# One weight ring that keeps its low parts in the loaded chunks, in a two-layer decoder step

## The chip, the cores and the metric

The program runs on one core of a Trainium2 chip. The metric is the time of one execution on the device in microseconds (us), the median of several executions. Lower is better.

## The reference

One inference step of a two-layer decoder trunk, all in float32, for 256 prompt tokens and 8 x 4 sample tokens (288 token columns in all, D_MODEL 2048, D_FF 5632). For each layer:

```
n  = RMSNorm(x)
h  = n @ w_in                      # (2048, 5632): q, k, v of windowed attention; q, k, v, gate of retention
o  = [ windowed attention with sinks and bias || gated retention with a carried state ]
x  = x + o @ w_o                   # (2048, 2048)
x  = x + (silu(n' @ w_gate) * (n' @ w_up)) @ w_down      # n' = RMSNorm(x); 2 x (2048, 5632), then (5632, 2048)
```

A last RMSNorm follows, and the key and value windows and the retention states are outputs too. Most of the work is the product of 288 token columns with four large weight matrices per layer.

## The kernel before, in words

**Products in three parts.** Every float32 weight w is split into a high part (w_hi, rounded to the type fp32r) and a low part w - w_hi, and every activation likewise (x_hi, x_lo). TensorE forms w_hi·x_hi + w_hi·x_lo + w_lo·x_hi: three matmuls of 128x128 weights with 288 columns for each 128x128 block (lines 1052, 1054 and 1056 of `products`).

**Rounds, chunks and pieces.** The weights are worked off in rounds, 98 per layer. A round multiplies 16 row blocks (k tiles) of 256 weight columns and fills one of the two accumulators `acc[0]` and `acc[1]` in PSUM. It has four chunks of four k tiles (512 KB each), one for each raw slot `raw[0..3]`, and each chunk is two pieces of two k tiles. So a round has eight pieces, numbered j = 0 to 7, piece j lies in slot j // 2, and a piece is 12 matmuls. The layer's rounds are 22 for w_in (6 for k, v and q, then 4 groups of 4 rounds that also carry attention and retention), 8 for w_o, 44 for gate and up, and 24 for w_down. In w_down three rounds make one output pair of 256 columns (44 k tiles), and the third has sizes (4, 4, 2, 2): its chunks 2 and 3 hold two k tiles each, its pieces 4 to 7 one each, so it takes three quarters of a full round. A layer has 8 such pairs.

**Who does what.** SyncE (SP) loads chunks (`load_round`, line 340). ScalarE (ACT) copies a piece of raw into `w_hi` (`split`, line 373). VectorE (DVE) subtracts and writes `w_lo` (`split`, line 685). TensorE (PE) multiplies. `w_hi` and `w_lo` have four buffers each, of one piece; piece j uses buffer j % 4. The semaphores: `raw_loaded[s]` (DMA landed), `hi_ready[q]` (ACT's copy done), `split_ready[q]` (DVE's subtraction done) and `ring_used[q]` (PE has multiplied a piece of that buffer). SP loads into raw slot s as soon as DVE has split the second piece of that slot, piece 2s + 1 of the round before. ACT may overwrite buffer q once PE has multiplied the piece four before.

**Order.** Each engine's program is an order written out by hand. ACT and DVE have splits put in between their other work. Around the end of an output pair of w_down (the last loop of ACT's and DVE's layer) it is, with r the pair's first round:

```
ACT:  split(r + 2, 0, 8, DOWN_ROUNDS[2]); split(r + 3, 0, LEAD + 1)      # LEAD + 1 = 4
      wait x_new; pair_squares; pair_hi;      then split(r + 3, 4, 8)
DVE:  split(r + 2, 0, 8, DOWN_ROUNDS[2]); split(r + 3, 0, LEAD)          # LEAD = 3
      add_to_residual(r + 2); split(r + 3, 3, 4); lo_of_pair;  then split(r + 3, 4, 8)
```

`add_to_residual` (line 977) adds the accumulator to the residual stream `x_res` when PE has finished the pair, and signals `x_new`. ACT's `pair_squares` (line 393) and `pair_hi` (line 385) wait for that, and DVE's `lo_of_pair` (line 697) waits for `pair_hi`. The last pair of a layer goes over into round 0 of the next layer, and after the last layer two chunks and three to four pieces of a round that is never multiplied are still loaded and split.

In the first gate/up rounds, ACT splits pieces 0 to 5 of the second round, then does the norm's square root (line 402, after a table load of its own), DVE takes the reciprocal (line 705) and evacuates the gate (line 740), ACT applies silu (line 645), and only then pieces 6 and 7 are split. GpSimd (POOL) adds squares (line 1360), loads and stores retention states (1 MB each, two loads and two stores per group) and moves caches with DMAs of its own.

Of the kernel before, what the change touches and what calls it, by code (L numbers as in the profile page):

```python
# [27 lines left out]
F32R = mybir.dt.float32r  # L28
# [4 lines left out]
P = 128  # L33
# [17 lines left out]
PAIR = 2 * P  # L51
# [7 lines left out]
PAIRS_PER_ACC = 41  # L59
FULL = (4, 4, 4, 4)  # L60
DOWN_ROUNDS = (FULL, FULL, (4, 4, 2, 2))
CREDIT = 2
X_PIECES = ((0, 2), (2, 4), (4, 8), (8, 12), (12, 16))
LEAD = 3
GLEAD = 6
# [45 lines left out]
def hybrid_trunk(nc, xT, cache_kT, cache_k, cache_v, state, rel_bias, w_in, sinks, sinksT, w_o, gainsT, w_gate_up,  # L111
# [4 lines left out]
    with ExitStack() as ctx:  # L116
        def sb(name, shape, dt=F32):
            return ctx.enter_context(nc.sbuf_tensor(name, shape, dt))

        def sem(name):  # L120
            return ctx.enter_context(nc.semaphore(name))
# [2 lines left out]
        x_res = sb("x_res", [P, KT, T])  # L124
        xg_hi = sb("xg_hi", [P, KT, T], F32R)
        xg_lo = sb("xg_lo", [P, KT, T], F32R)
        raw = [sb(f"raw{s}", [P, 4, PAIR]) for s in range(4)]
        w_hi = [sb(f"w_hi{q}", [P, 2, PAIR], F32R) for q in range(4)]
        w_lo = [sb(f"w_lo{q}", [P, 2, PAIR], F32R) for q in range(4)]
        cst = sb("cst", [P, TABLE_COLS])  # L130
        gains = sb("gains", [P, 2 * DEPTH + 1, KT])
        sink_p = sb("sink_p", [P, DEPTH, HEADS])
# [94 lines left out]
        gains_loaded = sem("gains_loaded")  # L227
        x_loaded = [sem(f"x_loaded{i}") for i in range(len(X_PIECES))]
        raw_loaded = [sem(f"raw_loaded{s}") for s in range(4)]
        hi_ready = [sem(f"hi_ready{q}") for q in range(4)]  # L230
        split_ready = [sem(f"split_ready{q}") for q in range(4)]
        ring_used = [sem(f"ring_used{q}") for q in range(4)]
        acc_read = [sem(f"acc_read{a}") for a in range(2)]
        bank_filled = {b: sem(f"bank_filled{b}") for b in range(4, 8)}
        bank_read = {b: sem(f"bank_read{b}") for b in range(4, 8)}
# [60 lines left out]
        def multiplied(e, r):  # L296


            e.wait_ge(ring_used[3], 2 * r + 3)

        def filled(e, name, layer, group=0):

# [25 lines left out]
        @block.sync  # L328
        def _(sp):
            load_x(sp, 0)  # L330

            def load_round(r, w, layer, n, kt0=0, sizes=FULL, chunks=4):
                kt = kt0
                for s in range(chunks):

                    j = 2 * s + 1
                    sp.wait_ge(split_ready[j % 4], 2 * r + j // 4 + 1)
                    block, t = kt // 4, kt % 4
                    src = w[bass.ds(layer, 1), bass.ds(n, 1), block:block + 1, :, t:t + sizes[s], :]
                    sp.dma_start(raw[s][:, 0:sizes[s], :],  # L340
                                 src.rearrange("l n b p t c -> p (l n b t) c")).then_inc(raw_loaded[s], 16)
                    kt += sizes[s]

            with sp.Fori(0, DEPTH) as layer:
                r0 = layer * ROUNDS
                for n, col in enumerate((IN_K, IN_V)):
                    load_round(r0 + n, w_in, layer, col // PAIR)
                with sp.Fori(0, 4) as i:
                    load_round(r0 + 2 + i, w_in, layer, i)
                with sp.Fori(0, RH) as g:  # L350
                    for n, col in enumerate((IN_QR, IN_KR, IN_VR, IN_GR)):
                        load_round(r0 + 6 + g * 4 + n, w_in, layer, g + col // PAIR)
                with sp.Fori(0, 8) as i:
                    load_round(r0 + R_O + i, w_o, layer, i)
                with sp.Fori(0, FT // 2) as i:
                    load_round(r0 + R_FFN + i * 2, w_gate_up, layer, i)
                    load_round(r0 + R_FFN + i * 2 + 1, w_gate_up, layer, i + FT // 2)
                with sp.Fori(0, 8) as i:
                    for n, sizes in enumerate(DOWN_ROUNDS):
                        load_round(r0 + R_DOWN + i * 3 + n, w_down, layer, i, 16 * n, sizes)  # L360

            load_round(DEPTH * ROUNDS, w_in, 0, 0, chunks=2)
# [3 lines left out]
        def _(act):  # L366
            def split(r, j0, j1, sizes=FULL):

                for j in range(j0, j1):
                    s, q, n = j // 2, j % 4, sizes[j // 2] // 2  # L370
                    act.wait_ge(raw_loaded[s], r * 16 + 16)
                    act.wait_ge(ring_used[q], 2 * r + j // 4 + 1)
                    nc.scalar.activation(w_hi[q][:, 0:n, :], raw[s][:, n * (j % 2):n * (j % 2) + n, :],  # L373
                                         ACT.Copy).then_inc(hi_ready[q], 1)

# [79 lines left out]
            for layer in range(DEPTH):  # L455
# [27 lines left out]
                with act.Fori(0, RH) as g:  # L483
                    done = layer * RH + g
                    r = r0 + 6 + g * 4
# [4 lines left out]
                    for h in range(2):  # L490
                        src = qT[:, 4 * h:4 * h + 4, bass.ds(g * 2 * DT + NP, 2 * DT)]
                        ins = nc.scalar.activation(
                            samp_q[:, 32 * h:32 * h + 32].rearrange("p (b h t) -> p b h t", b=2, h=4),
                            src.rearrange("p h (b t) -> p b h t", b=2), ACT.Copy)
# [61 lines left out]
                    for h in range(2):  # L556
                        ins = nc.scalar.activation(
                            cat_hi[:, 4 * h:4 * h + 4, bass.ds(g * 2 * DT + NP, 2 * DT)].rearrange(
                                "p h (b t) -> p b h t", b=2), samp_heads(h), ACT.Copy)
# [6 lines left out]
                    for b in range(2):  # L566

                        ins = nc.scalar.activation(kr_tok[:, b, :], bank("kr_tok", PAIR, P, PAIR * b), ACT.Copy,
                                                   scale=table("kdecay")[:, bass.ds(g * 2 + b, 1)])
# [26 lines left out]
                    for v in range(2):  # L596
                        filled(act, f"o{v}", layer, g)
                        ins = nc.scalar.activation(rot_tmp[:, v, :], bank(f"o{v}", T), ACT.Square)
# [24 lines left out]
                with act.Fori(0, 4) as i:  # L623
                    for c in range(2):
                        split_on(r0 + R_O + i * 2 + c, GLEAD + 1)
                        n = layer * 16 + i * 2 + c
# [32 lines left out]
                with act.Fori(0, 4) as i:  # L659
                    for c in range(2):  # L660
                        r = r0 + R_DOWN + i * 6 + 3 * c
# [4 lines left out]
                        n = layer * 16 + 8 + i * 2 + c  # L666
# [12 lines left out]
        def _(dve):  # L679
            def split(r, j0, j1, sizes=FULL):  # L680

                for j in range(j0, j1):
                    s, q, n = j // 2, j % 4, sizes[j // 2] // 2
                    dve.wait_ge(hi_ready[q], 2 * r + j // 4 + 1)
                    nc.vector.tensor_tensor(w_lo[q][:, 0:n, :], raw[s][:, n * (j % 2):n * (j % 2) + n, :],  # L685
                                            w_hi[q][:, 0:n, :].bitcast(F32),
                                            ALU.subtract).then_inc(split_ready[q], 1)

# [17 lines left out]
                dve.drain()  # L706


            for q in range(4):
                dve.sem_inc(split_ready[q], CREDIT)  # L710
            for a in range(2):
                dve.sem_inc(acc_read[a], 1)
            for b in (6, 7):
# [21 lines left out]
            for layer in range(DEPTH):  # L735
# [42 lines left out]
                with dve.Fori(0, RH) as g:  # L778
                    done = layer * RH + g
                    r = r0 + 6 + g * 4  # L780
# [83 lines left out]
                    for d in range(2):  # L864
                        ins = nc.vector.tensor_tensor(
                            q_own[:, d, :].rearrange("p (b x) -> p b x", b=DB)[:, :, 0:DT],
                            q_rot[:, d, NP:T].rearrange("p (b t) -> p b t", b=DB),
                            table("qdecay")[:, bass.ds(g * NS, NS)].rearrange("p (b t) -> p b t", b=DB), ALU.mult)
# [19 lines left out]
                    for h in range(2):  # L888
                        where = [x[:, 4 * h:4 * h + 4, bass.ds(g * 2 * DT + NP, 2 * DT)].rearrange(
                            "p h (b t) -> p b h t", b=2) for x in (cat_lo, cat_hi)]  # L890
                        ins = nc.vector.tensor_tensor(
                            where[0], samp_heads(h), where[1].bitcast(F32), ALU.subtract)
# [123 lines left out]
                with dve.Fori(0, 4) as i:  # L1016
                    for c in range(2):
                        r = r0 + R_DOWN + i * 6 + 3 * c
# [16 lines left out]
        def _(pe):  # L1035
            def products(r, a, x_hi, x_lo, kt0=0, kt_x=0, j0=0, j1=8, sizes=FULL, kts=KT, ready=None):

                for j in range(j0, j1):  # L1040
                    s, q, n = j // 2, j % 4, sizes[j // 2] // 2
                    k0 = kt0 + sum(sizes[0:s]) + n * (j % 2)
                    if ready is not None:
                        ready(k0, n)
                    pe.wait_ge(split_ready[q], 2 * r + j // 4 + 1 + CREDIT)
                    for t in range(n):
                        k = k0 + t
                        x = k - kt0 + kt_x
                        for c in range(2):
                            cols = slice(P * c, P * c + P)  # L1050
                            out = acc[a][:, c, :]
                            nc.tensor.matmul(out, w_hi[q][:, t, cols], x_hi[:, x, :], start=(k == 0),  # L1052
                                             stop=False, skip_group_check=True)
                            nc.tensor.matmul(out, w_hi[q][:, t, cols], x_lo[:, x, :], start=False,  # L1054
                                             stop=False, skip_group_check=True)
                            ins = nc.tensor.matmul(out, w_lo[q][:, t, cols], x_hi[:, x, :], start=False,  # L1056
                                                   stop=(k == kts - 1), skip_group_check=True)
                            if t == n - 1 and c == 1:
                                ins.then_inc(ring_used[q], 1)
# [9 lines left out]
                    ins = nc.tensor.matmul(bank(name, T), ones, x, start=(n == 0), stop=(n == len(parts) - 1))  # L1069
                ins.then_inc(bank_filled[BANK_OF[name]], 1)  # L1070

            for q in range(4):
                pe.sem_inc(ring_used[q], 1)
            pe.sem_inc(down_done, 1)

            for layer in range(DEPTH):
# [11 lines left out]
                if layer == 0:  # L1088
# [4 lines left out]
                                     start=True, stop=True)  # L1093
# [29 lines left out]
                with pe.Fori(0, RH) as g:  # L1123
                    done = layer * RH + g
                    r = r0 + 6 + g * 4
# [460 lines left out]
```

## Time and profile before

| | |
|---|---|
| median of 3 runs | 2620.09 us (2619.52 to 2621.95) |
| profiled execution, time | 2618.75 us |
| profiled execution, span | 2617.2 us |
| PE busy | 2587.1 us (99%), 19706 matmuls |
| DVE busy | 1486.0 us (57%) |
| ACT busy | 1251.2 us (48%) |
| POOL busy | 160.8 us (6%) |
| granted TensorE clock | 1.0 of 2.4 GHz (0.997 in the mean) |
| DMA | 458.97 MB, mean 175 GB/s |

The span is what the profiler saw of the program's instructions; the execution's own time is 1.55 us longer. "Busy" of PE counts modelled ends of pipelined matmuls, so that PE shows busy as long as matmuls follow one another.

### The profile page before, as it was taken

What the parts mean: (1) busy time and instruction counts of PE and PEld (TensorE: products, weight loads), DVE (VectorE), ACT (ScalarE), POOL (GpSimd) and SP (SyncE); (2) the same over time, 40 slices, a digit from 0 to 9 for tenths busy, and PEclk for the clock granted to TensorE, in tenths of its full rate; (3) what the DMA queues carried; (4) which work ended last, traced back from release to release, by engine and by line L of the source; (5) the groups of instructions that cost most, each with busy time, mean ns of one, the idle gap of its engine ahead of it and who ended that gap; (6) DMA issues with size and microseconds to landing.
All of it is one profiled execution on the core that took longest, in us unless ns stands there. A gap on an engine that the chain in (4) does not pass through costs nothing.

```text
span 2617.2 us, 53415 instructions
## 1 busy us (share of the span) xinstructions
PE 2587.1 (99%) x19706; PEld 2558.3 (98%) x19706; DVE 1486.0 (57%) x2405; ACT 1251.2 (48%) x2227; POOL 160.8 (6%) x235
## 2 busy tenths in 40 slices
PE   8999999999999999999999999999999999999997
PEld 8999999999999999999999999999999999999997
DVE  6566665555555555555455666665555555554555
ACT  6455555444444444444444555554444444444443
POOL 2211102000000000000020110120000000000000
PEclk9999999999999999999999999999999999999998
DMA  7666655555555555555564666555555555555554
GB/s 243 203 203 202 201 180 182 169 167 164 165 166 163 166 159 168 167 166 161 165 215 149 203 206 196 188 181 168 165 165 164 160 168 164 165 161 163 165 168 141
DMA packets 131389, 458.97 MB, mean 175 GB/s; under 512 B 16357, under 2 KB 18685, under 8 KB 131328
## 3 DMA queue, kind: packets, MB, share of 16 engines
q1 hardware_dynamic: 113328, 404.05, 49.8%
q0 software_dynamic: 14880, 48.39, 6.0%
q10 hardware_dynamic: 3120, 5.71, 0.6%
q8 instruction: 39, 0.64, 0.1%
q14 instruction: 22, 0.18, 0.0%
HBM read 436.18 MB, written 27.54 MB: 177 GB/s over the span
## 4 chain that ended last, share of the span: by engine, by line
PE 64%; issue 32%; DVE 2%; ACT 1%; POOLq 1%; DVEq 0%; DMA 0%; ACTq 0%; SPq 0%
PE ps L1052 20%; PE ps L1054 20%; PE ps L1056 20%; PE ps L1218 1%; PE ps L1277 1%; PE ps L1286 1%; DVE rot_tmp L959 0%; PE ps L1239 0%; DVE w_lo L685 0%; PE ps L1268 0%; POOLq L1361 0%; POOLq L1363 0%; DVE x_res L1030 0%; DVE rstd L705 0%; ACT w_hi L373 0%
## 5 line engine op out<-in xcount | busy, mean ns | idle before, releaser
L685 DVE TENSOR_TENSOR w_lo<-raw,w_hi 128x512 fp32r<-128x512 f32 x1572 | 1057.3, 679 | 874.7 <-ACT w_hi L373 855.2
L373 ACT ACTIVATE w_hi<-raw 128x512 fp32r<-128x512 f32 x1572 | 965.2, 621 | 1106.6 <-PE ps L1056 1101.4
L1052 PE MATMUL ps<-xg_hi,w_hi 128*128 128x288 f32 x4224 | 1264.3, 299 | 12.7 <-DVE w_lo L685 12.4
L1056 PE MATMUL ps<-xg_hi,w_lo 128*128 128x288 f32 x4224 | 1247.3, 295 | 0.0
L1054 PE MATMUL ps<-xg_lo,w_hi 128*128 128x288 f32 x4224 | 1245.4, 295 | 0.0
L1052 PEld LDWEIGHTS ps<-xg_hi,w_hi 128*128 128x128 f32 x4224 | 794.7, 188 | 21.4 <-issue 10.7
L1054 PEld LDWEIGHTS ps<-xg_lo,w_hi 128*128 128x128 f32 x4224 | 793.9, 188 | 0.6
L1056 PEld LDWEIGHTS ps<-xg_hi,w_lo 128*128 128x128 f32 x4224 | 794.3, 188 | 0.0
L1054 PE MATMUL ps<-cat_lo,w_hi 128*128 128x288 f32 x1024 | 303.4, 296 | 0.0
L1056 PE MATMUL ps<-cat_hi,w_lo 128*128 128x288 f32 x1024 | 302.2, 295 | 0.0
L1052 PE MATMUL ps<-cat_hi,w_hi 128*128 128x288 f32 x1024 | 300.8, 294 | 0.0
L1054 PE MATMUL ps<-hid_lo,w_hi 128*128 128x288 f32 x896 | 265.4, 296 | 0.0
L1056 PE MATMUL ps<-hid_hi,w_lo 128*128 128x288 f32 x896 | 264.4, 295 | 0.0
L1052 PE MATMUL ps<-hid_hi,w_hi 128*128 128x288 f32 x896 | 262.8, 293 | 0.0
L1052 PEld LDWEIGHTS ps<-cat_hi,w_hi 128*128 128x128 f32 x1024 | 192.8, 188 | 0.1
L1054 PEld LDWEIGHTS ps<-cat_lo,w_hi 128*128 128x128 f32 x1024 | 192.6, 188 | 0.1
L1056 PEld LDWEIGHTS ps<-cat_hi,w_lo 128*128 128x128 f32 x1024 | 192.5, 188 | 0.0
L1052 PEld LDWEIGHTS ps<-hid_hi,w_hi 128*128 128x128 f32 x896 | 168.8, 188 | 0.0
L1054 PEld LDWEIGHTS ps<-hid_lo,w_hi 128*128 128x128 f32 x896 | 168.5, 188 | 0.0
L1056 PEld LDWEIGHTS ps<-hid_hi,w_lo 128*128 128x128 f32 x896 | 168.4, 188 | 0.0
L1360 POOL TENSOR_TENSOR sq_acc<-sq_acc,pair_tmp 128x288 f32<-128x288 f32 x32 | 25.8, 806 | 1757.7 <-ACT pair_tmp L393 1757.7
L697 DVE SCALAR_TENSOR_TENSOR xg_lo<-x_res,gains,xg_hi (+1 forms) x72 | 52.7, 771 | 43.2 <-ACT xg_hi L385 43.1
(200 smaller groups left out, 1188.4 us busy)
## 6 DMA issues: line engine op xcount, KB each, us to landing
raw<-w_gate_up SPq DMA_DIRECT2D x352, 512.0 KB, 3.6
raw<-w_in SPq DMA_DIRECT2D x178, 512.0 KB, 3.7
raw<-w_down SPq DMA_DIRECT2D x160, 512.0 KB, 3.6
raw<-w_o SPq DMA_DIRECT2D x64, 512.0 KB, 4.0
st<-state POOLq DMA_DIRECT2D x16, 1024.0 KB, 10.1
new_rs<-st POOLq DMA_DIRECT2D x16, 1024.0 KB, 7.5
raw<-w_down SPq DMA_DIRECT2D x32, 256.0 KB, 2.6
yT<-x_res ACTq DMA_DIRECT2D x4, 576.0 KB, 3.1
```

Source lines behind the costliest of these rows:

```text
L373: nc.scalar.activation(w_hi[q][:, 0:n, :], raw[s][:, n * (j % 2):n * (j % 2) + n, :], ACT.Copy).then_inc(hi_ready[q], 1)
L685: nc.vector.tensor_tensor(w_lo[q][:, 0:n, :], raw[s][:, n * (j % 2):n * (j % 2) + n, :], w_hi[q][:, 0:n, :].bitcast(F32), ALU.subtract).th ...
L697: ins = nc.vector.scalar_tensor_tensor(xg_lo[:, bass.ds(t + c, 1), :], x_res[:, bass.ds(t + c, 1), :], gains[:, norm, bass.ds(t + c, 1)], ...
L1052: nc.tensor.matmul(out, w_hi[q][:, t, cols], x_hi[:, x, :], start=(k == 0), stop=False, skip_group_check=True)
L1054: nc.tensor.matmul(out, w_hi[q][:, t, cols], x_lo[:, x, :], start=False, stop=False, skip_group_check=True)
L1056: ins = nc.tensor.matmul(out, w_lo[q][:, t, cols], x_hi[:, x, :], start=False, stop=(k == kts - 1), skip_group_check=True)
L1218: ins = nc.tensor.matmul(bank("state_q", PAIR, NS, 0, NS * j), q_own[:, d, NS * b:NS * b + NS], st[:, 2 * b + d, :], start=(h + d == 0), s ...
L1277: ins = nc.tensor.matmul(bank("ret_st", PAIR, P, PAIR * d), kr_tok[:, b, P * d:P * d + P], vr_tok[:, b, :], start=(b == 0), stop=(b == 1))
L1286: ins = nc.tensor.matmul(bank(f"st{b}", PAIR, P, PAIR * d), k_own[:, b % OWN, P * d:P * d + P], v_stack[:], start=True, stop=True)
L1360: nc.gpsimd.tensor_tensor(sq_acc[:], sq_acc[:], pair_tmp[:, 0, :], ALU.add)
```

## The change

The low part of a piece is written by DVE over the raw piece that it was computed from: `raw_lo[s]` is a view, of type fp32r, of the same bytes as `raw[s]`. The four `w_lo` buffers go, and `w_hi` has eight buffers, one for each piece of a round, so that the memory used is the same and everything behind it keeps its address. TensorE reads the low part out of the raw slot. A raw slot is therefore free only once TensorE has multiplied it: SP waits for `ring_used[2s + 1]` of the round before and no longer for `split_ready`. The `CREDIT` that let the first loads pass is dropped. ACT may overwrite a high buffer once TensorE has multiplied the piece eight before.

```
@@ sizes and tiles
-CREDIT = 2
+        raw0 = nc.sbuf_base
         raw = [sb(f"raw{s}", [P, 4, PAIR]) for s in range(4)]
-        w_hi = [sb(f"w_hi{q}", [P, 2, PAIR], F32R) for q in range(4)]
-        w_lo = [sb(f"w_lo{q}", [P, 2, PAIR], F32R) for q in range(4)]
+        raw_lo = [nc.alloc_sbuf_tensor_at(f"raw_lo{s}", [P, 4, PAIR], F32R, offset=raw0 + s * 4 * PAIR * 4)
+                  for s in range(4)]
+        w_hi = [sb(f"w_hi{q}", [P, 2, PAIR], F32R) for q in range(8)]
...
@@ multiplied(e, r)
-            e.wait_ge(ring_used[3], 2 * r + 3)
+            e.wait_ge(ring_used[7], r + 2)
@@ SP, load_round
-                    sp.wait_ge(split_ready[j % 4], 2 * r + j // 4 + 1)
+                    sp.wait_ge(ring_used[j], r + 1)
@@ ACT, split
-                    s, q, n = j // 2, j % 4, sizes[j // 2] // 2
+                    s, q, n = j // 2, j, sizes[j // 2] // 2
                     act.wait_ge(raw_loaded[s], r * 16 + 16)
-                    act.wait_ge(ring_used[q], 2 * r + j // 4 + 1)
+                    act.wait_ge(ring_used[q], r + 1)
@@ DVE, split
-                    dve.wait_ge(hi_ready[q], 2 * r + j // 4 + 1)
-                    nc.vector.tensor_tensor(w_lo[q][:, 0:n, :], raw[s][:, n * (j % 2):n * (j % 2) + n, :],
+                    dve.wait_ge(hi_ready[q], r + 1)
+                    nc.vector.tensor_tensor(raw_lo[s][:, n * (j % 2):n * (j % 2) + n, :], raw[s][:, n * (j % 2):n * (j % 2) + n, :],
                                             w_hi[q][:, 0:n, :].bitcast(F32),
                                             ALU.subtract).then_inc(split_ready[q], 1)
@@ PE, products
-                    pe.wait_ge(split_ready[q], 2 * r + j // 4 + 1 + CREDIT)
+                    pe.wait_ge(split_ready[q], r + 1)
-                            ins = nc.tensor.matmul(out, w_lo[q][:, t, cols], x_hi[:, x, :], start=False,
+                            ins = nc.tensor.matmul(out, raw_lo[s][:, n * (j % 2) + t, cols], x_hi[:, x, :], start=False,
```

No engine's work changes its order. What changes is which semaphore each step waits for. SP's program at the third round of a w_down pair, before:

```order
L340 ISA [waits split_ready1]
L340 DMA raw<-w_down 128x1024
L340 ISA [waits split_ready3]
L340 DMA raw<-w_down 128x1024
L337 REGISTER_ALU
L340 ISA [waits split_ready1]
L340 DMA raw<-w_down 128x512
L340 ISA [waits split_ready3]
L340 DMA raw<-w_down 128x512
```

And in the changed kernel:

```order
L341 ISA [waits ring_used1]
L341 DMA raw<-w_down 128x1024
L341 ISA [waits ring_used3]
L341 DMA raw<-w_down 128x1024
L341 ISA [waits ring_used5]
L341 DMA raw<-w_down 128x512
L341 ISA [waits ring_used7]
L341 DMA raw<-w_down 128x512
```

The four loads are the same, and each now stands behind PE's use of its slot.

DVE's program over the end of a w_down pair in the changed kernel (raw_lo_49 is slot 0, raw_lo_50 slot 1, raw_lo_51 slot 2; ring_used7 is the end of the pair on PE):

```order
L686 TENSOR_TENSOR raw_lo_49<-raw,w_hi 128x512 [waits hi_ready0]
L686 TENSOR_TENSOR raw_lo_49<-raw,w_hi 128x512 [waits hi_ready1]
L686 TENSOR_TENSOR raw_lo_50<-raw,w_hi 128x512 [waits hi_ready2]
L976 ISA [waits ring_used7]
L976 TENSOR_TENSOR x_res<-ps,x_res 128x576
L686 TENSOR_TENSOR raw_lo_50<-raw,w_hi 128x512 [waits hi_ready3]
L696 ISA
L698 ISA [waits xg_hi_ready]
L698 SCALAR_TENSOR_TENSOR xg_lo<-x_res,gains,xg_hi 128x288
L698 ISA x2
L698 SCALAR_TENSOR_TENSOR xg_lo<-x_res,gains,xg_hi 128x288
L686 TENSOR_TENSOR raw_lo_51<-raw,w_hi 128x512 [waits hi_ready4]
```

The order is that of before: piece 2 of the next round, the residual addition, piece 3, the low parts of the activations, piece 4. Only the destination is another.

## Rows read from the trace of the kernel before

**Rows 1.** The page, part 1: busy us, share of the span, instructions.

```profile
PE 2587.1 (99%) x19706; PEld 2558.3 (98%) x19706; DVE 1486.0 (57%) x2405; ACT 1251.2 (48%) x2227; POOL 160.8 (6%) x235
```

**Rows 2.** Waits of PE: us in total, times, longest us.

```profile
PE ps L1052 <- DVE w_lo L685: 12.4, 12, 8.2
```

**Rows 3.** The page, part 5: the splits; busy us, mean ns; idle before, releaser.

```profile
L685 DVE TENSOR_TENSOR w_lo<-raw,w_hi 128x512 fp32r<-128x512 f32 x1572 | 1057.3, 679 | 874.7 <-ACT w_hi L373 855.2
L373 ACT ACTIVATE w_hi<-raw 128x512 fp32r<-128x512 f32 x1572 | 965.2, 621 | 1106.6 <-PE ps L1056 1101.4
```

**Rows 4.** Windows, layer 0's w_down: us, busy us (count) of PE, PEld, DVE, ACT, POOL; clock.

```profile
1020.00:1270.00 250.00, 250.00 (x1893) 250.00 (x1892) 123.38 (x191) 110.39 (x190) 9.70 (x12) 1.00 0.54 164
```

**Rows 5.** DMA issues and tile raw, window 1010 to 1280: KB each, us to landing.

```profile
raw<-w_down SPq DMA_DIRECT2D x78, 512.0 KB, 3.6
raw<-w_down SPq DMA_DIRECT2D x14, 256.0 KB, 2.6
DMA to landing us min/median/max: 2.4/3.6/4.7
```

**Rows 6.** Timeline of ACT over a pair's end in w_down: start us, us.

```profile
1095.69 0.63 ACT L373 ACTIVATE w_hi<-raw 128x512 fp32r<-128x512 f32 x1 [0.16 <-PE ps L1056]
...
1098.05 0.69 ACT L393 ACTIVATE pair_tmp<-x_res 128x576 f32 x1 [0.93 <-DVEq L978]
1098.64 0.94 ACT L385 ACTIVATE xg_hi<-x_res,gains  x2
```

**Rows 7.** Timeline of DVE, same stretch and a little before.

```profile
1087.62 0.69 DVE L685 TENSOR_TENSOR w_lo<-raw,w_hi 128x512 fp32r<-128x512 f32 x1 [0.89 <-ACT w_hi L373]
...
1095.56 1.49 DVE L685 TENSOR_TENSOR w_lo<-raw,w_hi 128x512 fp32r<-128x512 f32 x2 [0.16 <-ACT w_hi L373]
1096.96 0.75 DVE L977 TENSOR_TENSOR x_res<-ps,x_res 128x576 f32 x1
...
1099.76 1.55 DVE L697 SCALAR_TENSOR_TENSOR xg_lo<-x_res,gains,xg_hi  x2 [1.21 <-ACT xg_hi L385]
1101.24 1.88 DVE L685 TENSOR_TENSOR w_lo<-raw,w_hi 128x512 fp32r<-128x512 f32 x3
```

**Rows 8.** Timeline of PE: the pair's piece 3 ends; the next round's piece 4 begins.

```profile
1092.91 0.30 PE L1056 MATMUL ps<-hid_hi,w_lo 128*128 128x288 f32 x1
...
1102.57 0.30 PE L1052 MATMUL ps<-cat_hi,w_hi 128*128 128x288 f32 x1
```

**Rows 9.** Timeline of SP at 1088.2 to 1089.2.

```profile
1088.48 0.33 SPq L340 DMA_DIRECT2D raw<-w_down  x1
```

**Rows 10.** Timelines of PE and ACT in the second gate/up round of layer 0.

```profile
486.75 0.29 PE L1056 MATMUL ps<-xg_hi,w_lo 128*128 128x288 f32 x1
487.76 0.40 PE L1052 MATMUL ps<-xg_hi,w_hi 128*128 128x288 f32 x1 [0.72 <-DVE w_lo L685]
488.00 0.29 PE L1054 MATMUL ps<-xg_lo,w_hi 128*128 128x288 f32 x1
...
480.28 0.63 ACT L373 ACTIVATE w_hi<-raw 128x512 fp32r<-128x512 f32 x1 [0.96 <-PE ps L1056]
480.93 1.28 ACT L402 ACT_TABLE_LOAD   x1
482.22 0.50 ACT L402 ACTIVATE rstd<-ps,cst 128x288 f32<-128x288 f32 x1
```

**Rows 11.** The same round on DVE.

```profile
487.02 1.28 DVE L685 TENSOR_TENSOR w_lo<-raw,w_hi 128x512 fp32r<-128x512 f32 x2
```

**Rows 12.** Timeline of PE in group 1 of layer 0.

```profile
170.02 0.40 PE L1052 MATMUL ps<-xg_hi,w_hi 128*128 128x288 f32 x1 [0.25 <-DVE w_lo L685]
```

**Rows 13.** ACT before group 0, and landings of the loads issued at 87.0 and 90.3.

```profile
90.25 0.63 ACT L373 ACTIVATE w_hi<-raw 128x512 fp32r<-128x512 f32 x1 [0.96 <-PE ps L1056]
...
DMA to landing us min/median/max: 9.1/9.1/9.1
...
DMA to landing us min/median/max: 7.1/7.1/7.1
```

**Rows 14.** Timeline of ACT in round 0 of layer 0.

```profile
14.75 0.96 ACT L385 ACTIVATE xg_hi<-x_res,gains 128x288 fp32r<-128x288 f32 x2 [0.92 <-DMA x_res<-xT]
```

**Rows 15.** Timeline of PE at the end: the last norm's sum.

```profile
2602.77 1.33 PE L1069 MATMUL ps<-sq_acc,cst 128*128 128x288 f32 x2 [4.25 <-POOLq L1363]
```

**Rows 16.** Groups by form: a subtraction and a product of 576 columns on DVE.

```profile
L1000 DVE TENSOR_TENSOR pair_tmp<-pair_tmp,rstd 128x576 f32<-128x576 f32 x44 | 33.1, 752 | 1.6 <-ACT pair_tmp L645 1.6
L1007 DVE TENSOR_TENSOR hid_lo<-pair_tmp,hid_hi 128x576 f32 x28 | 21.3, 759 | 31.3 <-ACT hid_hi L650 31.3
```

More of the change, by code:

```diff
@@ L229, in hybrid_trunk @@
         raw_loaded = [sem(f"raw_loaded{s}") for s in range(4)]
-        hi_ready = [sem(f"hi_ready{q}") for q in range(4)]
-        split_ready = [sem(f"split_ready{q}") for q in range(4)]
-        ring_used = [sem(f"ring_used{q}") for q in range(4)]
+        hi_ready = [sem(f"hi_ready{q}") for q in range(8)]
+        split_ready = [sem(f"split_ready{q}") for q in range(8)]
+        ring_used = [sem(f"ring_used{q}") for q in range(8)]
         acc_read = [sem(f"acc_read{a}") for a in range(2)]
@@ L682, in split @@
                 for j in range(j0, j1):
-                    s, q, n = j // 2, j % 4, sizes[j // 2] // 2
-                    dve.wait_ge(hi_ready[q], 2 * r + j // 4 + 1)
-                    nc.vector.tensor_tensor(w_lo[q][:, 0:n, :], raw[s][:, n * (j % 2):n * (j % 2) + n, :],
+                    s, q, n = j // 2, j, sizes[j // 2] // 2
+                    dve.wait_ge(hi_ready[q], r + 1)
+                    nc.vector.tensor_tensor(raw_lo[s][:, n * (j % 2):n * (j % 2) + n, :], raw[s][:, n * (j % 2):n * (j % 2) + n, :],
                                             w_hi[q][:, 0:n, :].bitcast(F32),
@@ L706, in reciprocal_std @@
                 dve.drain()
-            for q in range(4):
-                dve.sem_inc(split_ready[q], CREDIT)
             for a in range(2):
@@ L1040, in products @@
                 for j in range(j0, j1):
-                    s, q, n = j // 2, j % 4, sizes[j // 2] // 2
+                    s, q, n = j // 2, j, sizes[j // 2] // 2
                     k0 = kt0 + sum(sizes[0:s]) + n * (j % 2)
@@ L1070, in sum_partitions @@
                 ins.then_inc(bank_filled[BANK_OF[name]], 1)
-            for q in range(4):
+            for q in range(8):
                 pe.sem_inc(ring_used[q], 1)
```

## The prediction

> **What bounds the kernel now.** I read the page's busy shares first: PE is busy 99% of the span [rows 1]. Its waits come next: for DVE's splits it waited 12.4 us in all, 8.2 of them once, at the start [rows 2]. In w_down 1893 matmuls take 250 us at full clock, 0.132 us each, without a gap [rows 4]. So a full round (96 matmuls) is 12.7 us, a piece (12 matmuls) 1.59 us, a one-tile piece of the third w_down round 0.79 us. PE can gain only its few waits, and any wait put before it is paid in full. ACT and DVE have room: their splits waited 1101 us for PE and 855 us for ACT [rows 3]; that is slack, worth nothing by itself. The question is therefore whether each piece still comes before PE wants it, and the place to look is where a piece is late already.
>
> **The instructions themselves.** Their number on PE, ACT and DVE is the same but for register work. DVE's in-place subtraction costs what one to another tile does: 576 columns take 752 ns in place and 759 ns out of place [rows 16]. ACT's copy is unchanged, PE reads as many weights. I cost these at nothing. The trace does not show whether PE's pace depends on where its weights lie; I keep 0.1% (3 us) for that in the range, to both sides.
>
> **The load that starts later.** A slot used to be free when DVE had split it; now PE must have multiplied it. In a full round the next load of slot s is then issued when piece 2s+1 has ended, and the slot is wanted three chunks (9.5 us) later. A 512 KB load takes 3.6 us to land, the two splits of a piece 0.63 and 0.69 us [rows 5, 6, 7], together 4.9. Slack 4.6 us: hidden in gate/up, w_o and most of w_in. Before, ACT could split a piece when PE had done the one four before it; now pieces 2s and 2s+1 can be split some 3.8 us after the slot's end, that is 2.4 pieces, so even earlier than before.
>
> **The pair ends in w_down.** Here the third round is short. Its chunks 2 and 3 take 3.2 us together, so chunk 1 ends only 3.2 us before the pair does, and slot 1 (pieces 2 and 3 of the next round) is loaded then. DVE has piece 2 of that round ahead of add_to_residual, and everything after it is a chain that waits link by link: the addition, ACT's square [0.93 <-DVEq] and pair_hi, DVE's low parts [1.21 <-ACT], then piece 4 [rows 6, 7]. Worked out on one of them:
> - Chunk 1's last matmul ends at 1092.91 + 0.30 = 1093.21 [rows 8]. SP issued 0.17 us after a DVE split's end (1087.62 + 0.69 = 1088.31, issue 1088.48) [rows 7, 9]; for PE's end I take 0.2, an estimate. Landing: + 3.6 = 1097.01 [rows 5]. That is the start of ACT's piece 2.
> - Before, ACT began that piece at 1095.69 [rows 6]. Lag 1.32 us.
> - DVE's piece 2 ended just before the addition at 1096.96 with no idle time between, so the addition and the whole chain slip by 1.32. Piece 4 was done at 1101.24 + 0.69 = 1101.93 [rows 7]; now 1103.25.
> - PE took piece 4 at 1102.57 [rows 8]. It resumes 0.05 us after such a split (487.02 + 0.69 = 487.71, matmul at 487.76), and the first matmul after a wait is followed after 0.24 instead of 0.13 us [rows 10, 11]. So PE goes on at 1103.30: 0.73 lost, and 0.11 for the restart, 0.84 us.
> Pieces 5 to 7 follow every 0.6 us on DVE and are in time. It happens at each pair end that a round follows: 7 in each layer and the one between the layers, 15 times 0.84 = **12.6 us**. After the very last pair the same three splits of a round nobody multiplies stand ahead of the last addition, and PE's last sum already waits 4.25 us for that chain [rows 15]: **+1.3 us**.
>
> How long the load takes decides this. From the nearest rows: 256 KB land in 2.6 us, a 512 KB load in up to 4.7 [rows 5]. I take 3.6, the median of 78 such loads in this very stretch; 4.2 would give 1.44 a time. By the Trainium skill (DMA: Bandwidth & Descriptors, Anatomy of one DMA) a DMA from GpSimd's queue takes about 2.0 us plus its bytes over 436 GB/s, 3.2 us for 512 KB; the row says 3.6 for SP's queue, and by 3.2 this term would be 6.6 us and not 12.6.
>
> **State loads at group 0 of layer 0.** While POOL's 2 MB of states come in, raw loads take 9.1 us (issued at 87.0) and 7.1 (at 90.3) [rows 13]; one issued at 85.6 I put at 8.7. ACT's piece 2 of group 0's first round began at 90.25, released by a piece that is four before it; so PE takes piece 2 at about 90.15 + 3 x 1.59 = 94.9. Slot 1 is free three pieces before 90.15, at 85.4, issued 85.6, landed 94.3, split 95.6: **+0.8**, with the restart. The next chunk lands just in time; in later groups and layer 1 the same count leaves PE's need met by under 1 us, so I add nothing there and keep it for the range.
>
> **What comes earlier.** Second gate/up round: ACT's last split before the norm waited for PE until 480.28, the table load and the square root followed, and PE later stood from 486.88 to 487.76 at piece 6 [rows 10]. Now these splits are done by then, the table load too, and the chain moves up by about 1.1 us: the wait of 0.88 and its restart go, 2 x 0.99 = **-2.0**. Groups: at piece 6 PE waits 0.25 [rows 12], with the restart about 0.4, at the end of a chain through the norm and gate that gets perhaps 0.15 us shorter (DVE's own work bounds it): 8 x 0.15 = **-1.0**, rounded down. Start: a round-1 load no longer runs beside the x pieces, for which ACT waited 0.92 [rows 14]; I take **-0.4** of 0 to 0.9.
>
> **Sum:** 12.6 + 1.3 + 0.8 - 2.0 - 1.0 - 0.4 = +11.3 us. The profiled execution took 2618.75, so 2630.1; the median of the runs lies 1.34 above it, which makes 2631.4.
>
> **The rivals.**
> - *Lighter:* a 512 KB load lands in 3.2 us, on the way to the 2.6 of 256 KB [rows 5]. Lag 0.92, 0.44 a time: 6.6 + 0.9 + 0.8 - 3.4 = +4.9, 2625.0. Against it: the median of 78. Chance 0.12.
> - *Heavier, in the groups:* each of the 8 groups has one stretch of 8 to 9 us landings; if a late ACT split there holds up the softmax or state steps behind it in its queue, at 1 to 2 us a group, 8 to 16 us more, about 2643. For it: ACT's program mixes both; against: there PE has its other products between the pieces, and my count leaves the pieces just in time. Chance 0.10.
> - *No effect:* the freed slot is not what decides, the chain at the pair ends has slack that I don't see, and only the small terms are left: 2619, within 0.2%. Against it: DVE's links show no idle time other than for each other. Chance 0.08.
> - *Faster:* ACT, no longer four pieces behind PE, shortens every chain that ends at a split. The pair ends would have to cost nothing, which holds when the lag is under 0.59 us, so a landing under 2.9 us; then -2.0, the whole 0.4 in 8 groups -3.2, start -0.9: 2614.0. Only 256 KB loads are that quick. Chance 0.04.
> - My forecast, 11.3 more: 0.66.
>
> **Numbers.** A measurement of this kernel can tell about 0.2%, 5.2 us. Slower by more: 0.66 + 0.10 + half of the lighter case, 0.82. Same: the other half and no effect, 0.14. Faster 0.04. My own case with landings of 3.4 to 4.2 us (0.64 to 1.44 a time) gives +8 to +21, and 3 us either way for the pace; the range takes the lighter case in and most of this: 2625 to 2641.
>
> **What would show it.** In the changed profile: PE's waits for the splits 15 more times at about 0.7 us, at each pair end of w_down, on the first matmul of piece 4; ACT waiting for the raw DMA there, and the addition 1.3 us later against the pair's end than before. Gate/up without a gap, also at piece 6 of its second round. DVE's split still 0.69 us. Wrong if w_down shows no PE waits, if new ones stand in the groups, or if 0.132 us per matmul has changed.

## The result, and the profile after

| | before | changed |
|---|---|---|
| median of 5 runs | 2621.52 us (2619.52 to 2621.95) | 2633.70 us (2632.11 to 2635.16) |
| ratio, 95% interval | | 1.0050 (1.0039 to 1.0062) |
| profiled execution: span | 2617.2 us | 2632.1 us |

The changed kernel is slower by 0.5%, 12.2 us in the medians and 14.9 us between the two profiled executions. The two differ because the profiled execution of the kernel before, at 2618.75 us, lies 2.8 us under its median. The readings below compare the two traces, so they add up to 14.9.

The page of the changed kernel: busy time by engine, and the two groups of splits (they answer to [rows 1] and [rows 3]).

```profile
PE 2591.5 (98%) x19706; PEld 2558.9 (97%) x19706; DVE 1435.7 (55%) x2405; ACT 1173.3 (45%) x2227; POOL 160.8 (6%) x235
...
L686 DVE TENSOR_TENSOR raw_lo<-raw,w_hi 128x512 fp32r<-128x512 f32 x1572 | 1007.9, 677 | 835.0 <-ACT w_hi L374 819.3
L374 ACT ACTIVATE w_hi<-raw 128x512 fp32r<-128x512 f32 x1572 | 892.3, 614 | 952.3 <-DMA raw<-w_gate_up 427.2
```

One split takes what it took (677 against 679 ns, 614 against 621), also with its result written in place, and their number is the same. ACT's busy time still fell by 78 us. The timelines below show why: the two pieces of a chunk are now copied back to back when the chunk lands, and where one instruction starts before the end shown for the last, the overlap counts once (1572 times 614 ns are 965 us, of which the page counts 892). Less busy is not less work here. What really changed is the releaser of ACT: PE before, the raw loads now.

Waits of PE, of ACT and of SP in the changed kernel: us in total, times, longest (the first answers to [rows 2]).

```profile
PE ps L1051 <- DVE raw_lo L686: 21.7, 28, 8.4
PE ps L1068 <- POOLq L1362: 5.4, 1, 5.4
```

```profile
ACT w_hi L374 <- DMA raw<-w_gate_up: 427.2, 264, 3.0
ACT w_hi L374 <- DMA raw<-w_down: 324.7, 162, 4.4
```

```profile
SPq L341 <- PE ps L1055: 2169.3, 782, 9.4
```

The last line is SP's: it now waits for PE's matmuls before it loads (782 times).

PE waits 28 times for DVE's low parts where it waited 12 times, and 9.3 us longer in all. Windows of layer 0's w_down, in the columns of [rows 4]:

```profile
1020.00:1270.00 250.00, 246.55 (x1852) 245.32 (x1851) 114.26 (x186) 99.06 (x187) 9.70 (x12) 1.00 0.52 160
```

In these 250 us there are 41 matmuls fewer than in [rows 4], 5.4 us of work, at the same clock. The landings there are those of [rows 5]:

```profile
raw<-w_down SPq DMA_DIRECT2D x75, 512.0 KB, 3.6
raw<-w_down SPq DMA_DIRECT2D x14, 256.0 KB, 2.5
```

The same pair end as in [rows 6] to [rows 9], in the changed kernel: timelines of SP, ACT, DVE and PE.

```profile
1094.64 3.51 SPq L341 DMA_DIRECT2D raw<-w_down  x3
```

```profile
1095.68 0.62 ACT L374 ACTIVATE w_hi<-raw 128x512 fp32r<-128x512 f32 x1
1098.28 1.15 ACT L374 ACTIVATE w_hi<-raw 128x512 fp32r<-128x512 f32 x2 [1.99 <-DMA raw<-w_down]
1100.65 0.69 ACT L394 ACTIVATE pair_tmp<-x_res 128x576 f32 x1 [1.22 <-DVEq L977]
1101.24 0.95 ACT L386 ACTIVATE xg_hi<-x_res,gains  x2
```

```profile
1098.95 0.69 DVE L686 TENSOR_TENSOR raw_lo<-raw,w_hi 128x512 fp32r<-128x512 f32 x1 [1.85 <-ACT w_hi L374]
1099.56 0.75 DVE L976 TENSOR_TENSOR x_res<-ps,x_res 128x576 f32 x1
1100.45 0.69 DVE L686 TENSOR_TENSOR raw_lo<-raw,w_hi 128x512 fp32r<-128x512 f32 x1
1102.35 1.56 DVE L698 SCALAR_TENSOR_TENSOR xg_lo<-x_res,gains,xg_hi  x2 [1.21 <-ACT xg_hi L386]
1103.84 2.48 DVE L686 TENSOR_TENSOR raw_lo<-raw,w_hi 128x512 fp32r<-128x512 f32 x4
```

```profile
1094.18 0.29 PE L1055 MATMUL ps<-hid_hi,raw_lo 128*128 128x288 f32 x1
...
1097.50 0.29 PE L1051 MATMUL ps<-cat_hi,w_hi 128*128 128x288 f32 x1
...
1103.74 0.29 PE L1055 MATMUL ps<-cat_hi,raw_lo 128*128 128x288 f32 x1
1104.67 0.37 PE L1051 MATMUL ps<-cat_hi,w_hi 128*128 128x288 f32 x1 [0.64 <-DVE raw_lo L686]
1104.88 0.29 PE L1053 MATMUL ps<-cat_lo,w_hi 128*128 128x288 f32 x1
```

PE has finished slot 1 (the pair's piece 3) at 1094.18 + 0.29 = 1094.47, and SP issues its next load 0.17 us later. The pair ends at 1097.50, where the next round's first matmul starts; before, it ended 1.28 us earlier in the trace, at 1096.22. Taken from the pair's end, ACT began piece 2 at -0.53 us before (1095.69) and at +0.78 now: a lag of 1.31 (1.29 in the mean of the 15 pair ends). The addition waits behind piece 2 on DVE, and every link after it keeps its gap, 1.21 us at the low parts as in [rows 7]. Piece 4 is split 7.0 us after the pair's end (1103.84 + 0.69 = 1104.53), and PE wanted it after four pieces, at 1103.87. PE goes on at 1104.67, 0.80 late, and the next matmul follows after 0.21 and not 0.13: 0.88 lost.

**Where the 14.9 us are.** I compared the end of each round in the two traces:

| place | us |
|---|---|
| 15 pair ends: piece 4 takes 2.21 to 3.06 us instead of 1.59 | +12.8 |
| last sum of PE, wait of 4.25 now 5.41 | +1.2 |
| group 0 of layer 0 | +0.9 |
| fifth w_in round of layer 1, beside state loads | +0.7 |
| w_o: one wait of 0.20 and one of 0.06, with their restarts | +0.8 |
| second gate/up round, twice | -2.0 |
| third w_in round (wait of 0.23 gone in layer 0), group 0 of layer 1 | -0.9 |
| groups 1 to 3 of both layers | -0.1 |
| start | +0.3 |
| rest of w_down: its rounds without waits are 0.4% slower in part | +1.3 |

### The profile page after: what moved, and what is told of

It is laid out like the page before. It is cut to its first block, busy times and chain, and to the rows that moved or that the text cites. A ratio compares the mean times of both kernels' runs of the same rounds, so it can differ in the third digit from the quotient of the medians.

```text
span 2632.1 us, 52771 instructions
## 1 busy us (share of the span) xinstructions
PE 2591.5 (98%) x19706; PEld 2558.9 (97%) x19706; DVE 1435.7 (55%) x2405; ACT 1173.3 (45%) x2227; POOL 160.8 (6%) x235
## 4 chain that ended last, share of the span: by engine, by line
PE 59%; issue 33%; DMA 3%; DVE 2%; DVEq 1%; ACT 1%; POOLq 1%; ACTq 0%; SPq 0%
PE ps L1051 18%; PE ps L1053 18%; PE ps L1055 18%; DMA raw<-w_down 1%; DVE raw_lo L686 1%; DMA raw<-w_in 1%; DMA raw<-w_o 1%; PE ps L1217 1%; PE ps L1276 1%; PE ps L1285 0%; DMA x_res<-xT 0%; DVE rot_tmp L958 0%; ACT w_hi L374 0%; PE ps L1238 0%; DVEq L977 0%
## 5 line engine op out<-in xcount | busy, mean ns | idle before, releaser
L686 DVE TENSOR_TENSOR raw_lo<-raw,w_hi 128x512 fp32r<-128x512 f32 x1572 | 1007.9, 677 | 835.0 <-ACT w_hi L374 819.3
L374 ACT ACTIVATE w_hi<-raw 128x512 fp32r<-128x512 f32 x1572 | 892.3, 614 | 952.3 <-DMA raw<-w_gate_up 427.2
L1055 PE MATMUL ps<-xg_hi,raw_lo 128*128 128x288 f32 x4224 | 1247.1, 295 | 0.0
L1055 PEld LDWEIGHTS ps<-xg_hi,raw_lo 128*128 128x128 f32 x4224 | 793.7, 188 | 0.0
L1055 PE MATMUL ps<-cat_hi,raw_lo 128*128 128x288 f32 x1024 | 301.6, 295 | 0.0
L1055 PE MATMUL ps<-hid_hi,raw_lo 128*128 128x288 f32 x896 | 263.6, 294 | 0.0
L1055 PEld LDWEIGHTS ps<-cat_hi,raw_lo 128*128 128x128 f32 x1024 | 192.4, 188 | 0.0
L1055 PEld LDWEIGHTS ps<-hid_hi,raw_lo 128*128 128x128 f32 x896 | 168.5, 188 | 0.0
L646 ACT ACTIVATE pair_tmp<-pair_tmp 128x576 f32<-128x576 f32 x44 | 30.2, 687 | 101.2 <-DVEq L996 101.2
```

Source lines behind the costliest of these rows:

```text
L646: nc.scalar.activation(pair_tmp[:], pair_tmp[:], ACT.Silu).then_inc(ffn_silu, 1)
L686: nc.vector.tensor_tensor(raw_lo[s][:, n * (j % 2):n * (j % 2) + n, :], raw[s][:, n * (j % 2):n * (j % 2) + n, :], w_hi[q][:, 0:n, :].bitc ...
L1055: ins = nc.tensor.matmul(out, raw_lo[s][:, n * (j % 2) + t, cols], x_hi[:, x, :], start=False, stop=(k == kts - 1), skip_group_check=True)
```

## The experiments

Every run below stands beside runs of the kernel before on the same chip. "Changed kernel" is the one whose result stands above.

**1. The addition ahead of the late piece.** If the chain behind piece 2 is the cause, DVE only has to do the addition first. Changed kernel with:

```
-                        split(r + 3, 0, LEAD)
+                        split(r + 3, 0, 2)
                         add_to_residual(c, r + 2, i, c)
-                        split(r + 3, LEAD, LEAD + 1)
+                        split(r + 3, 2, LEAD + 1)
```

> The changed kernel, with DVE's residual addition at each w_down pair end put before the split of piece 2 of the next round instead of behind it (nothing else moved). Theory 1 (the late load of slot 1 delays DVE's piece 2, and with it the addition and the chain behind it up to piece 4): the addition no longer waits for the load, the 15 pair-end waits on PE go (-13.8 us) and the last addition comes 1.2 to 1.8 us earlier: 2633.7 - 15.4 = about 2618.5, no PE wait in w_down. Theory 2 (reading the low parts out of the raw slots, or DVE's in-place write, slows an engine): no change, 2633 to 2634. Theory 3 (the loads are simply late: chunk 2's own load is what piece 4 waits for): the PE waits stay where they are, 2632 to 2634.

Measured: 2620.89 us (11 runs), ratio to before 1.0001 (0.9992 to 1.0010). ACT, DVE and the w_down window in its trace:

```profile
1096.13 1.15 ACT L374 ACTIVATE w_hi<-raw 128x512 fp32r<-128x512 f32 x2 [1.91 <-DMA raw<-w_down]
```

```profile
1095.87 0.76 DVE L976 TENSOR_TENSOR x_res<-ps,x_res 128x576 f32 x1 [0.86 <-PE ps L1055]
1096.79 1.29 DVE L686 TENSOR_TENSOR raw_lo<-raw,w_hi 128x512 fp32r<-128x512 f32 x2 [0.16 <-ACT w_hi L374]
1098.87 1.57 DVE L698 SCALAR_TENSOR_TENSOR xg_lo<-x_res,gains,xg_hi  x2 [0.79 <-ACT xg_hi L386]
1100.37 2.49 DVE L686 TENSOR_TENSOR raw_lo<-raw,w_hi 128x512 fp32r<-128x512 f32 x4
```

```profile
1020.00:1270.00 250.00, 250.00 (x1885) 250.00 (x1884) 116.35 (x190) 100.97 (x189) 10.12 (x12) 1.00 0.52 163
```

The load is as late as before the edit, and ACT waits 1.91 us for it. But the addition now starts 0.3 us after the pair's end (at 1095.55 in this trace), and piece 4 is split at 1101.06, 5.5 us after it. No wait is left in w_down, and the tail's wait is 4.2 us. So at the pair ends the late load costs nothing by itself; it costs what stands behind it in DVE's order. The median is 2.4 us above the expected 2618.5. In this trace the fifth w_in round of layer 1 takes 1.8 us longer than before and w_o 1.2, and w_down takes 2.4 us longer without a wait in it (last section).

**2. The late load alone.** The kernel before, with four high and four low buffers, and only SP's wait (and the numbers that go with it) changed:

```
-                    sp.wait_ge(split_ready[j % 4], 2 * r + j // 4 + 1)
+                    sp.wait_ge(ring_used[j % 4], 2 * r + j // 4 + 1)
...
-                    act.wait_ge(ring_used[q], 2 * r + j // 4 + 1)
+                    act.wait_ge(ring_used[q], 2 * r + j // 4 + 2)
...
-                pe.sem_inc(ring_used[q], 1)
+                pe.sem_inc(ring_used[q], 2)
```

> The kernel before with its four w_hi and four w_lo buffers, where only SP's wait is changed: a raw slot is loaded again once TensorE has multiplied its second piece. Theory 1: the whole loss is in this wait: 15 pair-end waits on PE of about 0.9 us (13.8), 1.2 at the end, 0.8 at group 0, and without the 2.0 that the eight high buffers give back in the second gate/up rounds: 2635 to 2638, slower than the changed kernel. Theory 2 (the place of the low parts costs the time): 2621 to 2622. Theory 3: as theory 1.

Measured: 2634.07 us (5 runs), ratio 1.0052 (1.0038 to 1.0065).

```profile
PE ps L1052 <- DVE w_lo L685: 21.1, 31, 8.1
PE ps L1069 <- POOLq L1363: 5.4, 1, 5.4
```

The whole loss is there without one byte written in place. Its median is 0.9 us under the range that I had expected: the pair ends cost 0.72 us each (10.9 in all) instead of 0.85. In the mean of the 15, ACT began piece 2 0.70 us after the pair's end instead of 0.76, and PE began piece 4 0.06 us after its split instead of 0.15. Why the second is shorter stays open. The waits in the second gate/up rounds are back, so the gain of 2.0 there belongs to the eight high buffers; so do the third w_in round and group 0 of layer 1, 2.9 us together.

**3. The short round in the middle.** The load is late because the last round before a pair's end is the short one. Changed kernel with the sizes in another order (and the k tiles of each round to match):

```
-DOWN_ROUNDS = (FULL, FULL, (4, 4, 2, 2))
+DOWN_ROUNDS = (FULL, (4, 4, 2, 2), FULL)
+DOWN_AT = (0, 16, 28)
```

> The changed kernel with w_down's short round second of the three (sizes 4,4,2,2 in the middle, a full round last), engine orders else the same. Now chunk 1 of the last round ends 6.4 us before the pair does, not 3.2, so slot 1 is loaded again 2.5 us before the pair's end. Theory 1: no pair-end waits, last addition on time: about 2618.5 to 2619.5. Theory 2: no change, 2633 to 2634. Theory 3 (loads simply late after a short round): the waits move into the third round of each pair, 16 of them, 2630 to 2640.

Measured: 2620.02 us (11 runs), ratio 0.9998 (0.9989 to 1.0007). No wait in w_down:

```profile
PE ps L1052 <- DVE raw_lo L687: 11.9, 13, 8.4
PE ps L1069 <- POOLq L1363: 3.8, 1, 3.8
```

Here the order on DVE is untouched, and the time between slot 1's end and the pair's end grew. The median is 0.5 us above the expected range; small waits at group 0, in the fifth w_in round of layer 1 and in w_o are still there, 0.5, 0.4 and 0.7 us. With experiment 1 this pins both halves of the mechanism: a load issued 2.9 us before the pair's end (1094.64 against 1097.50), and a chain that is queued behind it.

**4. The addition even later.** Changed kernel, with the addition behind piece 3 too (`split(r + 3, 0, LEAD + 1)` ahead of it).

> The changed kernel with DVE's residual addition at each pair end put behind piece 3 too (one more split, 0.69 us, in front of it). Theory 1: the chain to piece 4 slips by the same 0.69 us at 15 pair ends and once at the end: 2633.7 + 16 x 0.69 = 2644.7, PE waits of about 1.3 us each. Theory 2 and theory 3: the order of piece 3 and the addition doesn't matter, 2633 to 2635.

Measured: 2641.53 us (4 runs), ratio 1.0086 (1.0071 to 1.0102). The wait at the pair end that was shown above:

```profile
1105.34 0.37 PE L1050 MATMUL ps<-cat_hi,w_hi 128*128 128x288 f32 x1 [1.04 <-DVE raw_lo L686]
```

The pair ends now cost 1.35 us each, 0.50 more. I expected a whole split, 0.69. Two things make it less. Splits in a row start 0.60 us apart, so one more of them delays the addition by 0.60 and not by 0.69. And the loads happened to land sooner in this execution: ACT began piece 2 0.67 us after the pair's end in the mean, against 0.76. So the addition started 2.54 us after the pair's end instead of 2.04, and every gap behind it stayed. The wait at the end grew by 0.44. The direction holds, the size was read too high.

**5. The move of experiment 1 in the kernel before.** Whether the addition ahead of piece 2 is worth something of its own.

> Control: the kernel before with the same move as e1 (the residual addition before the split of piece 2). Theory 1: before the change piece 2 was split 0.7 us before the pair's end by ACT and was never late, so nothing is to be had at the pair ends but the last addition, 0.5 us earlier: 2620 to 2621, equal to before. If the order alone were worth something (rival to reading e1 as a repair), it would be some us below 2620.

Measured: 2621.19 us (11 runs), ratio 1.0000 (0.9991 to 1.0009). It is not: the place of the addition matters only once the load behind it is late.

**6. Loads of one piece.** A slot's half is free when its own piece is multiplied. Changed kernel with 256 KB loads, eight `raw_loaded` semaphores, and each piece at a fixed half of its slot:

```
-                for s in range(chunks):
-                    j = 2 * s + 1
+                for j in range(2 * chunks):
+                    s, n_kt = j // 2, sizes[j // 2] // 2
                     sp.wait_ge(ring_used[j], r + 1)
...
+                    sp.dma_start(raw[s][:, 2 * (j % 2):2 * (j % 2) + n_kt, :],
```

> The changed kernel with each slot loaded in two halves of 256 KB, each as soon as TensorE has multiplied its own piece (eight raw_loaded semaphores, a piece's half at a fixed place). Theory 1: piece 2's half is issued 4.6 us before the pair's end and lands (2.6 us) 2 us before it, piece 3's 0.4 us before it, so the addition is on time and the 15 waits go although the slots are still freed by TensorE: 2619 to 2620.5. Rival: twice the DMAs with half the length land later under load, ACT waits for them everywhere and the state-load stretches stall TensorE: 2625 or more.

Measured: 2619.19 us (11 runs), ratio 0.9994 (0.9985 to 1.0003).

```profile
raw<-w_down SPq DMA_DIRECT2D x153, 256.0 KB, 2.9
```

```profile
1094.58 0.63 ACT L373 ACTIVATE w_hi<-raw 128x512 fp32r<-128x512 f32 x1 [1.16 <-DMA raw<-w_down]
1096.20 0.63 ACT L373 ACTIVATE w_hi<-raw 128x512 fp32r<-128x512 f32 x1 [0.99 <-DMA raw<-w_down]
```

The load of piece 2 starts a piece (1.6 us) earlier and takes 0.7 us less, so ACT begins piece 2 1.75 us before the pair's end (1096.33 in this trace) and not 0.78 after it. DVE's order is that of the changed kernel. The waits at the pair ends are gone, and so are those in group 0, at layer 1's state loads and in w_o. Experiment 2, in which only the start of the loads was moved, has all of them (0.7, 0.75 and 0.8 us besides the pair ends), so they come from the late start of the loads.

**7 and 8. Piece 6 before the group's last step.** In the groups PE waits 0.25 us at piece 6 of a first round [rows 12]. With eight high buffers ACT can copy that piece sooner (`split(r + 4, 4, GLEAD + 1)` ahead of the wait for `mixed_ready`). Run 7 has this on top of experiment 3, run 8 on the kernel before.

> e3 (the changed kernel with the short round in the middle) and in the groups ACT splits piece 6 of the next group's first round before the last step of the group instead of after the query copies. If the 0.25 us wait of TensorE at piece 6 of each group (with its restart about 0.4) comes from that split standing behind ACT's copies, it goes 8 times: 2620.0 - 3 = 2617, below both kernels. Rival: ACT's waiting for the load of slot 3 there delays the gate's chain, and nothing or less is won: 2620 to 2623.

> Control for e9: the kernel before with the same move of piece 6 in the groups alone. ACT must there wait for TensorE's piece 2 before it may split piece 6, which is at about the same time as the load's landing in e9. If the move works by itself: 2620.7 - 3 = 2617.5, and the change has no part in it. If it needs the eight high buffers: 2620 to 2623.

Measured: 2619.73 us, ratio 0.9995 (0.9986 to 1.0004), and 2621.52 us, ratio 1.0002 (0.9993 to 1.0011), 11 runs each. The same place in run 7:

```profile
172.66 0.40 PE L1051 MATMUL ps<-xg_hi,w_hi 128*128 128x288 f32 x1 [0.33 <-DVE raw_lo L686]
```

Run 7 is a miss, and the reading that went with run 8 fails too: its time is in the range for "it needs the eight high buffers", but run 7 has them and gained nothing either. In both the wait moved by one piece, to piece 7, and a group takes as long as it did.

**9 and 10. Both pieces, on ACT and on DVE.** Pieces 6 and 7 ahead of the group's last step on ACT (`split(r + 4, 4, 8)`) and ahead of `scores(0)` on DVE (`split(r, GLEAD, 8)`); run 9 on experiment 6, run 10 on the kernel before. The splits around the start of w_o and of gate/up move with them.

> e6 (loads by piece) with the wait at piece 6 of each group taken on again after e9 only moved it to piece 7: ACT splits pieces 6 and 7 before the last step of the group, and DVE splits both before the scores. If TensorE's wait there comes from these two splits standing behind the query copies and the scores, about 0.4 us in each of 8 groups goes: 2619.2 - 3 = 2616, with no wait on a split in the groups. Rival: the wait goes over to the next thing that DVE or ACT is late with (softmax, round 1's first pieces), and the group's time stays: 2618.5 to 2620.

> Control for e11: the kernel before with the same move of pieces 6 and 7 in the groups. ACT must wait there for TensorE's piece 3 before it may split piece 7, some 6.4 us into the round, and has the gate's chain behind that. If eight high buffers are needed for the move: 2621 to 2626. If not: as much below 2621 as e11 is below 2619.2.

Measured: run 9 2618.18 us, ratio 0.9995 (0.9986 to 1.0004); run 10 2624.31 us, ratio 1.0019 (1.0010 to 1.0028), 11 runs each. In run 9 the wait moved on again, into the next round, and a group became only some 0.1 us shorter:

```profile
178.90 0.40 PE L1047 MATMUL ps<-xg_hi,w_hi 128*128 128x288 f32 x1 [0.24 <-DVE raw_lo L683]
```

In run 10 ACT waits for PE at a split (no high buffer is free), and PE waits for what ACT has behind it:

```profile
166.83 0.63 ACT L373 ACTIVATE w_hi<-raw 128x512 fp32r<-128x512 f32 x1 [0.96 <-PE ps L1053]
...
170.44 0.48 PE L1134 MATMUL ps<-kT,q_head 128*128 128x128 f32 x2 [0.52 <-ACT samp_q L492]
```

So with four high buffers this order costs time, and with eight (and loads by piece) it gains next to nothing. Run 9 has the lowest median of all, but its interval takes in 1.0: no version is shown to be faster than the kernel before. The changed kernel's own part is that it can be brought level with it.

## Why the prediction was right

The forecast of 2631.4 us was 2.3 below the median, in its range, and by its own main mechanism. Of the 2.3, 1.4 lie in the kernel before, whose median was 2620.09 over three runs and is 2621.52 over five. Against the profiled execution of before it said +11.3, measured +14.9. By its steps:

- **Lag of the load, 1.32 us.** Measured 1.31 at the pair end shown. SP issued 0.17 us after PE's end (estimate 0.2), and ACT began 3.64 us after the issue. Experiments 1 and 3 show that both the late issue and the order behind it are needed.
- **Pair ends, 15 times 0.84 = 12.6.** Measured 15 waits, on the first matmul of piece 4 each, 0.85 on average (0.62 to 1.47), 12.8. The largest is the first pair end of layer 1. At the pair end shown, PE resumed 0.14 us after the split and not 0.05, and its next matmul was 0.08 late and not 0.11.
- **Last addition +1.3.** Measured 1.2.
- **Group 0 of layer 0 +0.8.** Measured 0.9, but the number is right in part by luck. Piece 2, to which I gave the whole loss, cost 0.2, because its load (issued at 85.34) landed after 7.9 us and not 8.7. The next chunk, which I had landing just in time, was issued at 88.52 and took 8.5 us, and its first piece, piece 4, cost 0.6. The two places in the changed trace:

```profile
94.68 0.40 PE L1051 MATMUL ps<-xg_hi,w_hi 128*128 128x288 f32 x1
...
98.49 0.40 PE L1051 MATMUL ps<-xg_hi,w_hi 128*128 128x288 f32 x1 [0.37 <-DVE raw_lo L686]
```

- **Layer 1's state loads and w_o, at nothing.** Measured 0.7 and 0.8, both missing from the sum. I had kept the same effect as in group 0 for the range at layer 1's state loads, as a need met "by under 1 us"; with such a margin a wait should have been expected there. w_o I had called hidden, with a slack of 4.6 us for a landing of 3.6. But in its first round loads run beside POOL's 2 MB of state stores: the load issued at 369.89 landed after 8.1 us, and the one at the same place of layer 1 after 8.0.
- **Second gate/up round -2.0.** Measured -2.0. The splits and the table load are done earlier, in the changed trace ahead of any need:

```profile
479.55 1.16 ACT L374 ACTIVATE w_hi<-raw 128x512 fp32r<-128x512 f32 x2 [2.18 <-DMA raw<-w_gate_up]
480.72 1.28 ACT L403 ACT_TABLE_LOAD   x1
482.01 0.50 ACT L403 ACTIVATE rstd<-ps,cst 128x288 f32<-128x288 f32 x1
```

- **Groups -1.0.** This step failed: groups 1 to 3 of both layers gained 0.1 together. The wait at piece 6 was also in these six alone and not in eight; group 0 waits at piece 7, 0.36 us in layer 0 and 0.65 in layer 1, of which layer 1 gained 0.3. The wait at piece 6 is still 0.25 us:

```profile
170.68 0.40 PE L1051 MATMUL ps<-xg_hi,w_hi 128*128 128x288 f32 x1 [0.25 <-DVE raw_lo L686]
```

  I had taken a shorter chain from ACT having fewer buffers to wait for, though the same sentence said that DVE's own work bounds it. Runs 7 to 9 agree with that bound: when ACT is early the wait only moves on.
- **Start -0.4.** Measured +0.3; it was +0.1 in experiment 1 and +0.7 in experiment 3, which are the same program there, so neither value says anything.
- **Not foreseen:** the third w_in round (-0.6), and 1.3 us by which w_down's rounds without waits are slower in this execution (below).
- **In place on DVE, at nothing.** 677 ns against 679, right. PE's reading of low parts from the raw slots costs no more than the 0.4% of the last section, if anything: the changed kernel has rounds at either of the two durations that kernels with `w_lo` buffers have.

The errors had both signs. Groups, layer 1, w_o and the third w_in round together put the sum 1.5 us too low, the start 0.7 and the pace of the rounds 1.3.

**The Trainium skill's figure.** A 512 KB load landed after 3.6 us, in the changed kernel too, and the pair ends came out at 12.8 us. The estimate by the Trainium skill (DMA: Bandwidth & Descriptors, Anatomy of one DMA), 3.2 us by its figures for GpSimd's queue and 6.6 for the pair ends, is not borne out for SP's queue.

## What to carry to other kernels

When a buffer's release moves from one engine to a later one, count for each slot the time from the new release to the next use, at the shortest round and not at the usual one, and then read what is queued behind the first instruction that comes late. At the pair ends a late load was free as long as nothing that others wait for stood behind it; with such a step behind it, moving that one step ahead (experiment 1) or loading in smaller parts (experiment 6) was worth the whole loss there. Where doing one step earlier only moves a wait to the next piece, as in runs 7 to 9, look for the bound in the engine's own work between the two before reordering its supplier again.

## What the runs showed that I had not expected

A full round without waits takes one of two durations, 12.693 or 12.747 us for 96 matmuls, 0.4% apart, both at granted clock 1.00. Gate/up rounds took 12.747 in the median of every trace, w_down's second rounds 12.693 in both layers of the kernel before, 12.747 in both layers in experiments 1 and 6, 12.747 in layer 0 and 12.693 in layer 1 in experiment 5, and a mixture in the changed kernel. The windows of 250 us show it as 1893 matmuls in [rows 4] and 1885 in experiment 1, both without a wait. Experiment 5 in layer 0 and in layer 1:

```profile
1020.00:1270.00 250.00, 250.00 (x1885) 250.00 (x1884) 122.50 (x189) 109.62 (x189) 11.93 (x12) 1.00 0.54 163
2350.00:2550.00 200.00, 200.00 (x1515) 200.00 (x1514) 100.83 (x156) 90.71 (x157) 11.94 (x12) 1.00 0.56 168
```

Over the 16 pairs of w_down this is up to 2.3 us, much of the 3.5 us over which 21 executions of the kernel before lay (2618.36 to 2621.85). Kernels with and without `w_lo` show both, so where the low parts lie does not set it alone. A part in it is not excluded: of the layers without waits at their pair ends, the kernels with `w_lo` (the kernel before and runs 5, 8 and 10) have 12.693 in four of eight, and those without it (runs 1, 3, 6, 7 and 9) have 12.747 in all ten, each from a single profiled execution. Each of these 18 layers keeps one duration through all its full w_down rounds, while in the three kernels with waits at the pair ends (the changed kernel, experiments 2 and 4) it changes from pair to pair. What sets it stays open. It also means that a difference of 1 or 2 us between two single profiled executions of such a kernel is no effect of an edit until the rounds without waits have been compared.
